# Input of two tiles loaded through the weights' queue, with other places for their norms in the order

### Which function is being tuned?

```python
x = x + 0.5 * swiglu(rms_norm(x, g1), w_gate1, w_up1, w_down1)      # 1024 -> 2816 -> 1024
h = rms_norm(x, g_mix)
v, gate_b, gate_c, u = split(h @ w_in)
y_a = gate_b * causal_depthwise_conv(gate_c * v, conv_w)
y_b = groupwise_linear(trailing_means(u) - u) * pool_scale
x = x + concat(y_a, y_b) @ w_out
x = x + 0.5 * swiglu(rms_norm(x, g2), w_gate2, w_up2, w_down2)
out = rms_norm(x, g_final)
```

### What does the change do?

Before, the four DMAs for x of D and E stand in SyncE's queue behind A's four stores, and ahead of B's. Now GpSimd's queue issues them: D's two between slabs 2 and 3 of the second group's first gate and up projections, E's two between slabs 3 and 4. The squares and the norm of D and E take their places in the order at the same points, with other `late`. Also, A's final norm has a step of 300 instead of 800, the output projection of the second group has other `late` and `step`, and the loads of x count on a semaphore for each tile.

```diff
-                    norm_accum(t, o, late=(12000.0 if len(tiles) > 2 and t is not tiles[0] else 0.0))
+                    norm_accum(t, o, late=(8000.0 if len(tiles) > 2 and t is not tiles[0] else 0.0))
...
-                    writes=[r for k in range(n) for r in x_reg(t, c + k)], dma_key=("x", t.xslot, t.xcol, c), name="ldx",
+                    writes=[r for k in range(n) for r in x_reg(t, c + k)], dma_key=("x", t.name, c), name="ldx",
...
-        def end1(t):
-            norm_finish(t, G_FINAL, final=True, step=800.0)
-            if t is A:
-                load_x(Dt, 4)
-                load_x(E, 4)
+        def bring(t, late):
+            load_x(t, 4, "pool")
+            initial_norm(t, late=late, step=300.0)
+
         initial_norm(C)
-        down(2, [A, B], end1)
-        gateup(1, [C, Dt, E], 5, hooks={1: lambda: initial_norm(Dt, late=15000.0, step=300.0), 2: lambda: initial_norm(E, late=33000.0, step=300.0)})
+        down(2, [A, B], lambda t: norm_finish(t, G_FINAL, final=True, step=(300.0 if t is A else 800.0)))
+        gateup(1, [C, Dt, E], 5, hooks={3: lambda: bring(Dt, 6000.0), 4: lambda: bring(E, 18000.0)})
...
-        w_out([C, Dt, E], lambda t: norm_finish(t, G_FFN2, late=6000.0, step=700.0))
+        w_out([C, Dt, E], lambda t: norm_finish(t, G_FFN2, late=8000.0, step=300.0))
```

### What does the profiler show before the change?

The page is one execution under the profiler, slowest core; times in us unless marked ns, Lnnn a source line. Parts: engine busy times, 40 slices in busy tenths (PEclk is TensorE's granted clock), DMA queues, the critical chain, the costliest instruction groups (busy, mean ns, idle before and its releaser), DMA issues.

```text
span 1121.6 us, 17512 instructions; the slowest of 8 cores (1119.2 to 1121.6 us)
## 1 busy us (share of the span) xinstructions
PE 1102.4 (98%) x6400; PEld 626.2 (56%) x6400; DVE 413.4 (37%) x810; ACT 312.8 (28%) x648; POOL 54.4 (5%) x106
## 2 busy tenths in 40 slices
PE   6999999999999999999999999999999999999997
PEld 2654444444444444444446766675676676666656
DVE  3321112248773222132435222222877732222226
ACT  4411111125443114111225211112355421112123
POOL 3000000000000000000000000000000000000000
PEclk9999999999999999999999999999999999999999
DMA  9983221752752645326492762215708716322123
GB/s 193 185 149 70 53 52 27 117 85 38 125 103 40 113 77 133 54 39 112 84 217 93 123 118 52 53 28 92 123 1 136 129 31 121 64 53 53 27 53 151
DMA packets 20242, 99.93 MB, mean 89 GB/s; under 512 B 2752, under 2 KB 2880, under 8 KB 14144
## 3 DMA queue, kind: packets, MB, share of 16 engines
q0 software_dynamic: 14688, 82.98, 43.3%
q1 hardware_dynamic: 5040, 15.31, 4.0%
q10 hardware_dynamic: 432, 0.54, 0.1%
HBM read 172.32 MB, written 8.42 MB: 161 GB/s over the span
## 4 chain that ended last, share of the span: by engine, by line
PE 97%; DMA 1%; ACT 0%; DVE 0%; issue 0%; SPq 0%; DVEq 0%; ACTq 0%
PE ps L461 88%; PE ps L469 9%; DMA xs<-xT 1%; PE ps L819 0%; PE ps L509 0%; PE ps L798 0%; DVE xs L527 0%; ACT sq L483 0%; ACT L516 0%; SPq L780 0%; ACT rstd L516 0%; DVE acc L500 0%; ACT sq L796 0%; DVEq L862 0%; DVE hb L533 0%
## 5 line engine op out<-in xcount | busy, mean ns | idle before, releaser
L461 PE MATMUL ps<-hb,ring 128*128 128x512 bf16 (+2 forms) x3800 | 653.0, 334 | 0.0
L461 PEld LDWEIGHTS ps<-hb,ring 128*128 128x128 bf16 x3800 | 371.8, 98 | 275.0
L461 PE MATMUL ps<-hid,ring 128*128 128x512 bf16 (+2 forms) x1864 | 337.5, 343 | 0.0
L557 DVE TENSOR_TENSOR hid<-silu,ps 128x512 bf16<-128x512 f32 (+2 forms) x226 | 128.4, 571 | 415.1 <-PE ps L461 380.7
L461 PEld LDWEIGHTS ps<-hid,ring 128*128 128x128 bf16 x1864 | 182.3, 98 | 152.8
L554 ACT ACTIVATE silu<-ps 128x512 f32<-128x512 f32 (+2 forms) x226 | 113.3, 504 | 438.5 <-PE ps L461 400.8
L483 ACT ACTIVATE sq<-xs 128x512 bf16<-128x512 f32 (+2 forms) x151 | 76.9, 527 | 274.3 <-DVE xs L614 236.5
L614 DVE SCALAR_TENSOR_TENSOR xs<-ps,xs 128x512 f32<-128x512 f32 (+2 forms) x80 | 46.9, 586 | 164.0 <-PE ps L461 160.4
L442 POOL DMA_DIRECT2D ring<-wst x99 | 52.7, 541 | 1016.3 <-PE ps L461 802.1
L469 PE MATMUL ps<-hb,ring 128*128 128x512 bf16 (+2 forms) x456 | 81.0, 331 | 1.1 <-DVE hb L533 0.9
L533 DVE SCALAR_TENSOR_TENSOR hb<-xs,gains_sb,rstd 128x512 bf16<-128x512 f32 (+2 forms) x128 | 70.8, 615 | 30.2 <-ACT rstd L519 30.2
(11 more groups left out here) (46 smaller groups left out, 201.6 us busy)
## 6 DMA issues: line engine op xcount, KB each, us to landing
ring<-wst POOLq DMA_DIRECT2D x47, 1024.0 KB, 12.2
ring<-wst POOLq DMA_DIRECT2D x32, 704.0 KB, 6.9
xs<-xT SPq DMA_DIRECT2D x12, 512.0 KB, 10.0
ring<-wst POOLq DMA_DIRECT2D x8, 768.0 KB, 10.0
outT<-xs SPq DMA_DIRECT2D x12, 512.0 KB, 8.3
ring<-wst POOLq DMA_DIRECT2D x12, 256.0 KB, 14.7
xs<-xT SPq DMA_DIRECT2D x2, 528.0 KB, 10.1
outT<-xs SPq DMA_DIRECT2D x4, 264.0 KB, 2.1
```

The lines of the kernel that those rows point to most:

```text
L461: ins = pe.matmul(banks[bank][:, 0:W], lhsT=l, rhs=r, start=(i == 0), stop=(i == n - 1))
L557: S.add("dve", lambda e, si=si, bu=bu, W=W, t=t, f=f: e.tensor_tensor(out=hid_ap(t, f), in0=silu[:, si, 0:W], in1=banks[bu][:, 0:W], op=AL ...
```

### How long did it take before?

| | |
|---|---|
| time, median of 2 (range) | 1123.56 us (1123.35 to 1123.77) |
| profiled execution | 1123.63 us |
| its span, slowest core (all cores) | 1121.6 us (1119.2 to 1121.6) |
| TensorE matmul busy | 1102.4 us, 98% |
| VectorE, ScalarE, GpSimd busy | 413.4, 312.8, 54.4 us |
| share of TensorE in the chain that ended last | 97% |
| moved by DMA | 99.93 MB, mean 89 GB/s |
| granted TensorE clock, all cores | 0.998 to 0.999 |

### What was expected?

TensorE's matmuls were taken to bound the kernel. From 1123.6 us, 0.9 us of waits at D's first matmuls were subtracted, with a small allowance for a late slab: 1123.1 us, range 1122.2 to 1126.0 us.

### Faster or slower?

New time over old: 1.0035, so close to no change.

The median of 10 runs is 1127.05 us (1126.17 to 1129.76), of the kernel before 1123.35 us in 9 (1123.03 to 1123.77); the ratio is 1.0035, 95% interval 1.0025 to 1.0045. The profiled execution's spans are 1124.3, 1117.2, 1123.3, 1117.5, 1124.4, 1116.7, 1117.8 and 1124.4 us for cores 0 to 7: in each pair of neighbours one core is 6 to 8 us later than the other, where before all lay between 1119.2 and 1121.6 us. In all 11 executions whose spans were listed, exactly one core of each pair was late, now the one and now the other.

A forecast was written before the change was run, and what follows sets the result against it.

The forecast's parts named there:

- what bounds the kernel: TensorE's matmuls, busy throughout 290 to 560 and 700 to 1000 us; where the change acts TensorE loses 1.02 us.
- the time at which D's loads begin: In the weights' queue behind A's stores: D's loads of x begin at about 564 us, instead of 572.94 us before.
- Its 14 us: Time for stores (2.1 MB) and slab 2 (1.05 MB) at 219 GB/s, after which D's loads begin.
- just so: Slab 4 of C, wanted at 589 us, arrives at 588 us with half of B's stores, 593 us with all.
- The sum: Forecast time: 1123.6 - 0.9 us, with a small allowance for a late slab, giving 1123.1 us.
- the gain: At D's first matmuls: about 0.9 us, mostly waits of 0.22 us for D's normalized chunks, go away.
- the price: The slack of slabs 3 and 4, wanted at about 582 and 589 us; slab 3 in time, slab 4 just so.
- The forecast's rival: B's stores and a DMA gap delay slab 4 to 593 us; TensorE stands 4 us, about 1127 us; no separate chance.

### Why was the prediction wrong?

**The main cause.** x of D and E (the last two of the five token tiles) was put into the same in-order queue as the weights, ahead of slabs 3 and 4, the last two that C runs alone, and D's x has to wait for A's stores. In each pair of neighbouring cores one came out 6 to 8 us later than the other. On such a late core (core 7) GpSimd's queue issued nothing from 547.17 to 562.29 us, where two slabs went out before. E's x then landed at about 584.6 us and slab 4 at 592.05 us, while TensorE wanted slab 4 at 588.7 us and came to the ones matmul that closes E's norm at 587.25 us, where it stood for 4.28 us. Taking that matmul out of the way alone left 1127.77 us (a wait of 5.00 us for slab 4); putting slab 4 ahead of E's x alone left 1127.77 us (4.48 us at the matmul); both together gave 1121.67 us, under the 1123.5 us of the kernel before. With x back on SyncE's queue and the other changes kept it was 1124.02 us.

**Right: what bounds the kernel, and on half of the cores the time at which D's loads begin.** The forecast said that TensorE has idle time only where the change acts, and that D's loads would be issued at about 564 us. (Its 14 us, counted from A's first store at 551.94 us, would give 566 us; the forecast does not say where it counts from.) The first was issued at 561.61 to 562.72 us on the four late cores, and at 557.38 to 558.85 us on the others.

**Wrong: that slab 4 comes "just so".** This is the step that cost the forecast. It let slab 4 land at 588 us, with half of B's stores in front of it, against a need at 589 us, and gave 593 us for all of them. Slab 4 landed at 591.2 to 592.7 us on the four late cores and at 585.0 to 588.2 us on the other four, so times near both results occurred, on different cores of one chip. The time is that of the slowest core, so the late one had to be taken. The pair shows in the rows of neighbours: core 4's first load of x was issued at 561.61 us and core 5's at 557.38 us, 4.2 us apart, though C's first matmul came only 1.2 us apart (560.25 and 559.06 us, each from its core's own start).

```profile
561.61 0.53 POOL L780 DMA_DIRECT2D xs<-xT  x1 [14.53 <-DVE xs L614]
```

A's stores took 9.1 to 9.6 us to land on core 4 and 6.0 to 6.2 us on core 5. This was there to be read before the change: the loads of x began at 564.07 to 566.87 us on cores 0, 3, 5 and 7 and at 572.37 to 572.94 us on their neighbours, and the forecast read only the slowest, core 4.
On the HBM Reference page, section Specifications (TRN2), the Trainium skill says that the two cores of a domain share its bandwidth, and that each gets about 358 GB/s when both stream. Core 7 moved 241 GB/s from 566 to 592 us, while slab 4 was outstanding, and its neighbour 221 GB/s from 562 to 588 us; both are less than that share, which is the same for both, so it does not say why one core of a pair is late. One core of every pair, and only one, was late in each of 11 executions; where the two meet was not tried, and this cause stays open.

**Wrong: the matmul that was not looked for.** The sum held the arrival of the slabs against TensorE's needs, but not the second consumer of x. The scheduler puts the ones matmul of a norm where its own model has the data ready, and TensorE takes its instructions in that order. With E's load moved, that matmul went from inside D's first slab to 40 matmuls ahead of the end of C's fifth. E's normalized chunks were not wanted before 619.73 us, when E's first slab began. So an urgent place was given to work with 28 us to spare, on an arrival that came too late for it on every late core (waits of 3.44 to 4.28 us). Part of that lateness is ScalarE's order: the second half of E's x lay ready from 584.6 to 588.28 us while ScalarE did D's norm.

**Wrong in size: the gain and the price.** The forecast put the gain at 0.9 us, the four marked waits of 0.22 us in D's first slab, and laid them to the late loads of x. The waits went away as it said, but that reason does not hold: before, the same four waits stood on all eight cores, though the loads of x began anywhere from 564.07 to 572.94 us, and nothing waited for x. D's squares ran right behind the same silu of C on core 0 (586.41 us) and on core 4 (588.62 us), at the place that the list scheduler had given them. With x back on SyncE's queue there were five such waits on every core. By these rows the earlier place in the plan took them away, and not the earlier arrival; no run moved the place alone. They were also worth more than marked. Before, D's first 32 matmuls ran from 596.72 to 602.65 us, 5.93 us; after, on core 7, from 601.73 to 605.33 us, 3.60 us. The gain was 2.33 us, since each pair of matmuls paced by VectorE also loses time that the rows count as busy.
The Trainium skill, on the page Perfetto Trace Analysis, section Tensor Engine Instruction (MATMUL, LD_WEIGHTS), says that a matmul's end in the profile is estimated, not observed; the 2.33 us saved against 0.88 us of marked waits fit that.
The price of a wait was larger as well. After it, the granted clock was lower. The windows of core 7 in the changed kernel (start:end, length, then TensorE, weight loads, VectorE, ScalarE and GpSimd busy, clock, DMA share, GB/s):

```profile
587.25:591.50 4.25, 0.01 (x1) 0.00 (x0) 4.11 (x12) 3.31 (x8) 0.00 (x0) 0.95 0.99 211
591.50:595.00 3.50, 3.47 (x10) 1.36 (x11) 0.69 (x2) 2.17 (x3) 0.00 (x0) 0.57 1.06 225
595.00:602.00 7.00, 7.00 (x35) 3.26 (x34) 4.54 (x10) 2.48 (x3) 0.00 (x0) 1.00 0.17 34
```

TensorE stood still for 4.25 us, then had 0.57 of its clock, mostly the lower of its two levels (1.2 of 2.4 GHz), and the 40 matmuls behind the wait took 10.19 us, where the 40 before it took 8.80 us: 1.39 us more.

**The sum nearly closes.** From C's first matmul to E's first, core 4 before took 617.05 - 561.64 = 55.41 us and core 7 after 619.73 - 560.87 = 58.86 us, 3.45 us more: 4.28 (the wait) + 1.39 (the clock) - 2.33 (D's first slab) = 3.34 us, which leaves 0.11 us unassigned. Core 5, which had no wait, took 612.03 - 559.06 = 52.97 us. The time rose by 3.70 us.

**The way to a slower kernel was named, with 1127 us.** The forecast's rival let B's stores delay slab 4 to 593 us and TensorE stand still for 4 us. It had the queue's lateness right, and was given too little weight: the stated range ended at 1126.0 us. That its figure met the measured 1127.05 us is in part luck. Its 4 us was one of two waits that hide each other, and it left out both the clock's price (1.39 us on core 7) and the larger gain in D's first slab (2.33 us instead of 0.9), which about cancel.

### What carries over to other kernels?

Before a transfer goes into an in-order queue, ask what it waits for: its wait is handed to everything behind it, and the deadline to check is that of the last urgent item behind it, on the slowest core. Read such a stage on every core of the kernel before: here neighbours already differed by 6 to 8 us. When a wait vanishes without any gain, look for the next deadline underneath: here two misses of 3 to 5 us covered each other, and each one's cure alone was worth nothing. A matmul that an automatic order places as soon as its model has the data ready is a bet on that model; in the runs here, the place behind D's first slab cost nothing.

### What did the runs show of the hardware that was not expected?

- A wait of TensorE costs more than its length. On the four late cores, waits of 3.44 to 4.28 us were followed by 40 matmuls that took 1.40 to 2.87 us longer than on core 5, the most behind the shortest wait. Behind waits of 4.48 and 5.00 us in two of the other runs the loss was 2.8 and 2.15 us. In the first microseconds behind the wait the granted clock was 0.57 of full speed on core 7 and 0.50 in these two runs.
- Two neighbouring cores with the same program differ by 7.7 us (core 5's 1116.7 against core 4's 1124.4 us), always one of a pair, after they began C's tile only 1.2 us apart.
- The marked waits of matmuls that VectorE paces, 0.88 us, were little more than a third of what such pacing cost, 2.33 us.
